# Turned gates ahead of the odd heads, one selection step skipped behind a branch's last sample, and norms in two halves

## The chip, the cores and the metric

The kernel runs on one core of one Trainium2 chip, as one launch. The metric is the device time of an execution in microseconds (us). Before the change three runs took 1676.39, 1676.50 and 1676.73 us; the median is 1676.5 us.

## The reference

The program is one inference step of a hybrid encoder with two layers, in float32. There are 1024 prompt frames (a sequence) and 8 sample requests of 16 frames each with 512 cached positions. In each layer:

```
h = RMSNorm(x);  p = h @ w_in[l]
A: 4 query heads share one K/V head; each query attends to its top-k keys
   by an indexer score  sum_h w[h] * relu(q_idx[h] . k_idx);  k = min(256, L // 4)
B: 4 heads, causal, logits += F[t] - F[s],  F = cumsum(log_sigmoid(...))
C: 4 heads, own chunk of 64 and the 8 chunks before, bias by clipped distance
M: 4 heads, cross attention into 256 memory tokens
x = x + concat(o_A * silu(g_A), o_B * silu(g_B), o_C * silu(g_C), o_M * silu(g_M)) @ w_out[l]
```

The output is RMSNorm(x) by a last gain after both layers, and the new keys and values of every branch.

## The kernel before

Tokens lie in nine tiles of 128: eight of the prompt and one of the samples (`ST_`, 8 requests of 16 frames). A layer projects the tiles unit by unit (a unit is a chunk of `w_in`'s columns for one tile: A1, B1, B2, C1, C2, M1, A2, ...), and between the units attends in *packs*: `(branch, tile, first head, number of heads)` for the prompt, four heads at once or two where there are many keys, and `(branch, "s0".."s3", ...)` for the samples. Every engine walks through one list, written by `program_order()`, and does those steps that are its own, in that order; semaphores hold a step until what it reads is there. So PE, DVE, ACT and the queues each run in program order, and a late step holds all that stands behind it on its engine. A pack's steps are:

- S (PE): scores, queries by keys, into the banks psS. L (DVE, line 1882 or 1884): logits with bias and negated maximum. E (ACT, L1539): exponentials with their sums.
- Z (DVE, L1894 and L1898): the reciprocal of the sums, and the pack's gate columns times it. Its end counts the semaphore `scaled`.
- T (PE, through `turn`, L1061): transposes of the probabilities into psT, for the even heads (hp=0) and, later, the odd heads (hp=1); ACT copies them out (L1548). Between the two, and between T of the odd heads and V, stand matmuls of the projection (L1148).
- V (PE): first the gate columns are turned by transposes into the right half of the accumulator's bank in psX (one for two heads, through `turn`, so also L1061), then the values' matmuls (L1351) go into its left half. ACT copies the turned gate out (L1554), and DVE multiplies (L1916). V waits for the copied probabilities (`pt_act`), for `scaled` and for the bank.
- R and GT (PE): after a branch's last sample pack the samples' results are gathered (L1360) and their gate is turned into psT; DVE multiplies the two (L1922). The next transposes into that half of psT wait for this multiply.

The banks psX are two; `acc_slots` gives every use its bank in the order of the program. Branch A's key selection is a search by bits on DVE: 33 steps "bit" and 32 "rest" of counting scores above a threshold (L1607, TENSOR_SCALAR_CACHE_REDUCE, for all tiles), then for each tile equals, ranks and mask (L1824 to L1836). `select(time)` emits these pieces into B, C and the first part of M as a unit's time allows (`pace`), two or three times per unit.

At a layer's end the output projection (G, L1177, eight matmuls of 256 columns into a psX bank, seven bank uses for two tiles) is added to the residual by DVE (L1716), and the tile's next norm stands among these steps: ACT squares and takes the root, DVE inverts (L1645) and multiplies 128x1024 by the inverse and the gain (L1650; L1630 for half of the very last tile).

Of the kernel before, what the change touches and what calls it, by code (L numbers as in the profile page):

```python
# [22 lines left out]
P = 128  # L23
# [77 lines left out]
def is_sample(pack):  # L101
    return isinstance(pack[1], str)
# [47 lines left out]
def program_order():  # L150
# [85 lines left out]
    def operands():  # L236
        turn_units()
        if gather:
            emit("GT", gather.pop())

    def settle():

        odd_heads()
        exponentials()
        old = pipe.pop()
        if pipe[1]:
            emit("V", pipe[1])
        if old and is_sample(old) and old[2] == PAIRS - 1:
            emit("R", old[0])
            gather.append(old[0])  # L250

    def project(c, t, two_packs=False):

        time = pace[0] / (4 if two_packs else 2)
        select(time)
        if two_packs:
            emit("Pp", c, t, 0, 1)
            operands()
            emit("Pp", c, t, 1, 3)
            odd_heads()  # L260
            select(time)
            add_sums(2)
            emit("Pp", c, t, 3, 4)
            settle()
            advance(queue.pop(0) if queue else None)
            select(time)
            emit("Pp", c, t, 4, 5)
            operands()
            emit("Pp", c, t, 5, 7)
        else:  # L270
            emit("Pp", c, t, 0, 2)
            operands()
            emit("Pp", c, t, 2, 5)
        odd_heads()
        select(time)
        add_sums(2)
        emit("P", c, t)
        if c == "A2":
            to_turn.append((c, t))
        elif c in ("C1", "M1") and t == ST_:  # L280
            emit("Q", (c[0], "s0", 0, 1))
# [25 lines left out]
    for l in range(DEPTH):  # L307
# [94 lines left out]
                queue.append(("A", f"s{j}", j, 1))  # L402

        outs = [("O0", 0), ("O0", 1), ("O1", 0), ("O1", 1), ("O0", 2), ("O1", 2), ("O0", 3), ("O0", ST_), ("O1", 3), ("O1", ST_)]
        to_norm, normed = [], []

        def normalize():
            if to_norm:
                t = to_norm.pop(0)
                emit("norm", t, ahead=1)  # L410
                if last:
                    emit("y", t, ahead=1)
                else:
                    normed.append(t)

        def turn_normed():
            if normed:
# [2 lines left out]
        def multiply(c, p):  # L420

            for n in range(7):
# [4 lines left out]
                if n == 3:  # L427
                    odd_heads()
                if n in (1, 3):
                    normalize()  # L430
                if n >= 5:
                    turn_normed()
            if c == "O1" and p < 2:
# [102 lines left out]
def acc_slots(o):  # L536
# [3 lines left out]
    for l, s in o:  # L540
# [4 lines left out]
        elif s[0] == "V":  # L545
            slot[u], values_since = 1 - latest, True
    return slot


def parts(br):  # L550
# [80 lines left out]
def encoder(nc, d):  # L631
# [3 lines left out]
    with ExitStack() as ctx:  # L635
# [99 lines left out]
        S = Units(sem, "scores", [psS[:, k, :] for k in range(2)], s_uses)  # L735
        T = Units(sem, "turned", [psT[:, k, :] for k in range(2)], t_uses)
        x_slot = acc_slots(order)
        X = Units(sem, "acc", [psX[:, k, :] for k in range(2)], list(x_slot), x_slot)


# [312 lines left out]
        def _(pe):  # L1053
# [16 lines left out]
            for l, s in order:  # L1070
# [218 lines left out]
                elif k == "T":  # L1289
                    p, hp = s[1:]  # L1290
                    pe.wait_ge(*probs.on((p, [i for i in range(heads(p)) if i % 2 == hp][-1])))
                    for g, cols in enumerate(turns(p)):
                        u = (s, g)
                        pe.wait_ge(T.empty(u).sem, T.free(u))
# [34 lines left out]
                elif k == "V":  # L1329
# [8 lines left out]
                    pe.wait_ge(X.empty(s).sem, X.free(s))  # L1338
                    o = X.ap(s)
                    kb = key_tiles(br, t)  # L1340
                    for i in range(0, nh, 2):
                        g = (h0 + i) // 2
                        turn(o[:, W + i // 2 * P:W + (i // 2 + 1) * P], gates(br)[:, t, g * P:(g + 1) * P])
                    for i in range(0, nh, 2):
# [223 lines left out]
        def _(dve):  # L1568
# [42 lines left out]
            for l, s in order:  # L1611
# [20 lines left out]
                elif k == "norm":  # L1632
# [14 lines left out]
                    if u[1][0] == "r" and l < DEPTH and n != ST_:  # L1647
                        dve.wait_ge(*x_saved[n].on("O0", l - 1))
                        dve.wait_ge(*x_saved[n].on("O1", l - 1))
                    v.scalar_tensor_tensor(out=normed_place(l, n), in0=src, scalar=rstd[:, 2, n:n + 1],  # L1650
                                           in1=gain, op0=ALU.mult, op1=ALU.mult).then_inc(normed.sem, 1)
                elif k == "turn":
                    n = s[1]
                    if comes_turned(l, n):
# [667 lines left out]
```

## Time and profile before

| what | us |
|---|---|
| median of three runs | 1676.5 |
| the profiled execution's own time | 1673.46 |
| its span | 1671.7 |
| PE busy in the span | 1646.8 (99%) |
| DVE busy | 1092.6 (65%) |
| ACT busy | 624.0 (37%) |
| POOL busy | 280.9 (17%) |
| PE's granted clock, mean | 0.999 |

The span is the stretch from the first to the last instruction in the trace; the profiled execution's own time is 1.8 us longer, and 3.0 us under the median. PE is busy nearly all the time at a full clock, so the time can be cut only by less work on PE or by fewer waits of PE. The waits of PE by line are the view to begin with; the timelines of PE and DVE show for each wait which instruction stood in front of the one that was waited for.

### The profile page before, as it was taken

The numbers are of one execution on the slowest core, as the hardware profiler recorded it, in microseconds if no ns is written. First come the engines' busy times: TensorE is split into PE (matmuls) and PEld (weight loads), VectorE is DVE, ScalarE is ACT, GpSimd is POOL, SyncE is SP. The second block draws the span as 40 slices with busy tenths as digits, with TensorE's granted clock in tenths as the row PEclk, the third lists the DMA queues.
The fourth block names the chain that finished last, engine by engine and source line by source line (L and its number), as shares of the span: only waits on it lengthen the run. The fifth ranks groups of instructions, "written<-read, shape, count | busy, mean of one in ns | idle before, by whom it ended". The sixth has DMA issues, their size and how long they took to land.

```text
span 1671.7 us, 28349 instructions
## 1 busy us (share of the span) xinstructions
PE 1646.8 (99%) x9815; PEld 1113.6 (67%) x9815; DVE 1092.6 (65%) x2849; ACT 624.0 (37%) x1509; POOL 280.9 (17%) x476
## 2 busy tenths in 40 slices
PE   9999999999999999999999999999999999999998
PEld 4466666766668755688754766666666787556885
DVE  4747888788878433655445288887888783347454
ACT  3632333423344445432134323343333434554311
POOL 1233322100010020023021423220000010201210
PEclk9999999999999999999999999999999999999999
DMA  9443324122132341202251523341233133412031
GB/s 339 159 172 101 130 96 144 40 78 94 64 134 96 95 128 53 82 28 89 102 179 50 172 79 130 93 145 42 79 111 104 73 111 103 123 35 83 1 101 63
DMA packets 46381, 171.32 MB, mean 102 GB/s; under 512 B 11472, under 2 KB 11952, under 8 KB 43040
## 3 DMA queue, kind: packets, MB, share of 16 engines
q1 hardware_dynamic: 29632, 130.68, 23.1%
q0 software_dynamic: 16608, 38.83, 7.1%
q8 instruction: 80, 1.31, 0.3%
q14 instruction: 61, 0.50, 0.1%
HBM read 141.83 MB, written 30.73 MB: 103 GB/s over the span
## 4 chain that ended last, share of the span: by engine, by line
PE 73%; DVE 20%; issue 3%; ACT 1%; DVEq 1%; POOL 1%; ACTq 1%
PE psX L1148 39%; DVE lower L1607 13%; PE psX L1177 10%; PE psT L1061 7%; PE psX L1351 6%; PE psS L1284 5%; DVE work L1884 3%; PE psS L1204 2%; PE psX L1061 1%; ACT gate L1411 1%; DVE gate L1687 1%; PE psX L1326 0%; PE psS L1260 0%; PE psS L1061 0%; PE psS L1253 0%
## 5 line engine op out<-in xcount | busy, mean ns | idle before, releaser
L1148 PE MATMUL psX<-wring,hT 128*128 128x512 f32 (+2 forms) x1504 | 604.5, 545 | 0.0
L1607 DVE TENSOR_SCALAR_CACHE_REDUCE lower<-sc,thr 128x640 uint8<-128x640 f32 (+5 forms) x462 | 407.2, 933 | 17.4 <-issue 9.4
L1148 PEld LDWEIGHTS psX<-wring,hT 128*128 128x128 f32 x1504 | 271.4, 190 | 217.7 <-issue 210.0
L1148 PE MATMUL psX<-hT,wring 128*128 128x256 f32 (+1 forms) x1600 | 327.8, 359 | 0.0
L1548 ACT COPY work<-psT 128x512 f32<-128x512 f32 (+2 forms) x352 | 157.1, 487 | 411.4 <-PE psT L1061 411.1
L1148 PEld LDWEIGHTS psX<-hT,wring 128*128 128x128 f32 x1600 | 274.1, 190 | 31.1 <-issue 2.0
L1539 ACT ACTIVATE work<-work,stat 128x256 f32<-128x256 f32 (+7 forms) x288 | 199.4, 693 | 119.6 <-DVEq L1887 103.3
L1061 PEld LDWEIGHTS psT<-con,work 128*128 128x128 f32 x1080 | 121.8, 141 | 73.7 <-issue 53.5
L1061 PE MATMUL psT<-con,work 128*128 128x128 f32 x1080 | 159.1, 279 | 9.0 <-DVE gate L1922 9.0
L1884 DVE CUSTOM_DVE_ANT_0 work<-psS,bias 128x640 f32<-128x640 f32 (+7 forms) x120 | 86.2, 718 | 37.2 <-issue 22.9
L1932 POOL DMA_DIRECT2D scratch_oscr<-gate x54 | 30.6, 567 | 356.9 <-DVEq L1918 304.9
L1284 PE MATMUL psS<-kv,qT 64*128 64x512 f32 (+3 forms) x384 | 69.9, 482 | 1.5 <-DVE stat L1884 1.5
L1884 DVE CUSTOM_DVE_ANT_0 work<-psS,sc 128x384 f32<-128x384 f32 (+5 forms) x48 | 42.8, 891 | 39.8 <-PE psT L1061 34.9
L1351 PE MATMUL psX<-work,kv 128*64 128x128 f32 x1056 | 68.2, 277 | 0.0
L1351 PEld LDWEIGHTS psX<-work,kv 128*64 128x64 f32 x1056 | 56.7, 137 | 12.8 <-issue 12.3
L1177 PE MATMUL psX<-wring,hT 128*128 128x256 f32 x256 | 58.1, 380 | 0.0
L1716 DVE TENSOR_TENSOR kv<-psX,kv 128x256 f32<-128x256 f32 (+1 forms) x70 | 37.0, 535 | 29.6 <-PE psX L1177 28.7
L1716 DVE TENSOR_TENSOR xr<-psX,xr 128x256 f32<-128x256 f32 (+1 forms) x70 | 36.9, 535 | 28.0 <-PE psX L1177 27.0
L1530 ACT ACTIVATE work<-psS 128x640 f32<-128x640 f32 (+5 forms) x52 | 39.1, 752 | 42.4 <-PE psS L1204 25.8
L1539 ACT ACTIVATION_READ_ACCUMULATOR work<-work,stat 128x1 f32 x288 | 53.7, 187 | 0.0
L1916 DVE TENSOR_TENSOR gate<-psX,gate 128x256 f32<-128x256 f32 (+1 forms) x64 | 22.9, 358 | 46.1 <-ACTq L1556 39.4
L1284 PEld LDWEIGHTS psS<-kv,qT 64*128 64x128 f32 x384 | 32.7, 186 | 30.4 <-issue 24.7
(283 smaller groups left out, 1902.6 us busy)
## 6 DMA issues: line engine op xcount, KB each, us to landing
wring<-in_w SPq DMA_DIRECT2D x16, 2048.0 KB, 8.5
cache<-in_kB SPq DMA_DIRECT2D x16, 512.0 KB, 5.7
cache<-in_vB SPq DMA_DIRECT2D x16, 512.0 KB, 4.8
cache<-in_kC SPq DMA_DIRECT2D x16, 512.0 KB, 6.7
cache<-in_vC SPq DMA_DIRECT2D x16, 512.0 KB, 4.8
scratch_oscr<-gate POOLq DMA_DIRECT2D x54, 128.0 KB, 2.0
hT<-scratch_oscr SPq DMA_DIRECT2D x18, 384.0 KB, 3.0
kv<-in_x SPq DMA_DIRECT2D x9, 512.0 KB, 5.5
```

Source lines behind the costliest of these rows:

```text
L1061: return pe.transpose(out, src, ident)
L1148: mm = pe.matmul(out, lhs, rhs, start=(kt == 0), stop=(kt == KT - 1))
L1177: mm = pe.matmul(X.ap(s)[:, 0:W], lhs[:, kt, :], rhs[:, kt, :], start=(kt == 0), stop=(kt == KT // 2 - 1))
L1204: mm = pe.matmul(S.ap(u)[:, c0:c1], qT[half, h // 2, t * P:(t + 1) * P], kA[half, 0, c0:c1], start=True, stop=True)
L1284: mm = pe.matmul(S.ap((s, hp))[:, at + c0:at + c1], q[half, :], keys[half, k0 + c0:k0 + c1], start=True, stop=True)
L1351: mm = pe.matmul(o[64 * hp:64 * hp + 64, i // 2 * P:(i // 2 + 1) * P], v, turned_buf(hp)[:, at:at + P], start=(b == 0), stop=(b == len(kb) ...
L1530: nc.scalar.activation(index_buf(l, s)[:, 0:L], S.ap(s)[:, 0:L], ACT.Relu).then_inc(S.empty(s).sem, 1)
L1539: nc.scalar.activation(x, x, ACT.Exp, scale=-1.0, bias=stats(p)[:, 0, i:i + 1], accum_out=stats(p)[:, 1, i:i + 1]).then_inc(probs.sem, 1)
L1548: nc.scalar.copy(turned_buf(hp)[:, 512 * g:512 * g + w], T.ap(u)[:, 0:w]).then_inc(T.empty(u).sem, 1)
L1607: v.tensor_scalar(lower[:, at:at + STRIP_L[t]], sc[:, o], thr[:, n:n + 1], 0.0, ALU.is_lt, ALU.add, accum_out=below[:, n:n + 1])
L1716: last = v.tensor_tensor(x, X.ap(s)[:, 0:W].unsqueeze(1).to_broadcast([P, c1 - c0, W]), x, ALU.add)
L1884: last = v.tensor_tensor_reduce(dst, src, b_, -1.0, -NEG, ALU.add, ALU.min, nm)
```

## The change

Three edits. (1) `gates_ahead` finds the packs of the prompt for which no bank of psX is begun between the odd heads' transposes and V; for these, 80 of 88, the turned gates (112 of 128 transposes) are moved from V to just ahead of the odd heads' transposes, and with them the waits for `scaled` and for V's bank. (2) In `project`, the second `select(time)` is left out where the pack that leaves the pipe next is a branch's last sample pack, so that its gathering R follows. (3) Each norm's multiply is two instructions of 512 columns, "norm" and "norm2", and the second is emitted one G later.

PE at tile 2 of branch B, layer 0, from the scores' sample part on: `psT<-con,work` are the transposes of the odd heads, `psX<-con,gate` the turned gates, `psX<-work,kv` the values. Before:

```order
L1148 MATMUL psX<-hT,wring 128x256 x10
L1061 MATMUL psT<-con,work 128x128 x6
L1148 MATMUL psX<-hT,wring 128x256 x6
L1061 MATMUL psX<-con,gate 128x128 x2
L1351 MATMUL psX<-work,kv 64x128 x12
L1284 MATMUL psS<-kv,qT 128x512 x4
```

Now:

```order
L1183 MATMUL psX<-hT,wring 128x256 x10
L1096 MATMUL psX<-con,gate 128x128 x2
L1096 MATMUL psT<-con,work 128x128 x6
L1183 MATMUL psX<-hT,wring 128x256 x6
L1391 MATMUL psX<-work,kv 64x128 x12
L1319 MATMUL psS<-kv,qT 128x512 x4
```

The two turned gates stand ahead of the six odd heads' transposes instead of behind the six projection matmuls; no instruction is added.

DVE behind branch B's last sample pack (within tile 4), layer 0: `work,stat<-psS` are logits (L), `lower,below<-sc,thr` counts of the selection, `gate<-psX,gate` V's multiply, `gate<-psT,gate` R's multiply, the two rows with `stat` at the end Z. Before:

```order
L1884 ISA work,stat<-psS,xr 128x640
L1884 ISA stat 128x1
L1607 TENSOR_SCALAR lower,below<-sc,thr 128x640
L1607 TENSOR_SCALAR lower,below<-sc,thr 128x768
L1607 TENSOR_SCALAR lower,below<-sc,thr 128x640
L1607 TENSOR_SCALAR lower,below<-sc,thr 128x384
L1916 TENSOR_TENSOR gate<-psX,gate 128x128
L1922 TENSOR_TENSOR gate<-psT,gate 128x256
L1894 RECIPROCAL stat<-stat 128x2
L1898 TENSOR_TENSOR gate<-gate,stat 128x128
```

Now:

```order
L1930 ISA work,stat<-psS,xr 128x640
L1930 ISA stat 128x1
L1962 TENSOR_TENSOR gate<-psX,gate 128x128
L1968 TENSOR_TENSOR gate<-psT,gate 128x256
L1940 RECIPROCAL stat<-stat 128x2
L1944 TENSOR_TENSOR gate<-gate,stat 128x128
L1930 ISA work,stat<-psS,bias 128x768
L1930 ISA stat 128x1
L1647 TENSOR_SCALAR lower,below<-sc,thr 128x640
L1647 TENSOR_SCALAR lower,below<-sc,thr 128x768
L1647 TENSOR_SCALAR lower,below<-sc,thr 128x640
L1647 TENSOR_SCALAR lower,below<-sc,thr 128x384
```

The four counts of one "rest" step went from ahead of the two multiplies to behind the next pack's Z and logits. The same happens behind C's last sample pack, and the lag of the selection is not made up: in C and M each piece stands one or two steps later than before, and its last piece (the mask of tile 7) is emitted one unit later.

DVE in the output projection of layer 1, at the second norm there: `xr<-psX,xr` and `kv<-psX,kv` are the residual's adds, `rstd<-rstd` the inverse, `rstd,gate` the norm's multiply. Before:

```order
L1645 RECIPROCAL rstd<-rstd 128x1
L1650 SCALAR_TENSOR_TENSOR xr<-xr,rstd,gate 128x1024
L1716 TENSOR_TENSOR xr<-psX,xr 128x256
L1716 TENSOR_TENSOR kv<-psX,kv 128x256
L1716 TENSOR_TENSOR kv<-psX,kv 128x512
L1716 TENSOR_TENSOR xr<-psX,xr 128x256
```

Now:

```order
L1685 RECIPROCAL rstd<-rstd 128x1
L1690 SCALAR_TENSOR_TENSOR xr<-xr,rstd,gate 128x512
L1762 TENSOR_TENSOR xr<-psX,xr 128x256
L1762 TENSOR_TENSOR kv<-psX,kv 128x256
L1695 SCALAR_TENSOR_TENSOR xr<-xr,rstd,gate 128x512
L1762 TENSOR_TENSOR kv<-psX,kv 128x512
L1762 TENSOR_TENSOR xr<-psX,xr 128x256
```

Two adds of 256 columns, which free a psX bank each, stand between the two halves instead of behind the whole; at other norms it is one add, or none.

```diff
--- before.py
+++ after.py
@@ -238,14 +238,20 @@
         if gather:
             emit("GT", gather.pop())
 
+    def gathers_next():
+
+        old = pipe[-1]
+        return old and is_sample(old) and old[2] == PAIRS - 1
+
     def settle():
 
         odd_heads()
         exponentials()
+        gathers = gathers_next()
         old = pipe.pop()
         if pipe[1]:
             emit("V", pipe[1])
-        if old and is_sample(old) and old[2] == PAIRS - 1:
+        if gathers:
             emit("R", old[0])
             gather.append(old[0])
 
@@ -272,7 +278,8 @@
             operands()
             emit("Pp", c, t, 2, 5)
         odd_heads()
-        select(time)
+        if not gathers_next():
+            select(time)
         add_sums(2)
         emit("P", c, t)
         if c == "A2":
@@ -402,16 +409,26 @@
                 queue.append(("A", f"s{j}", j, 1))
 
         outs = [("O0", 0), ("O0", 1), ("O1", 0), ("O1", 1), ("O0", 2), ("O1", 2), ("O0", 3), ("O0", ST_), ("O1", 3), ("O1", ST_)]
-        to_norm, normed = [], []
-
-        def normalize():
+        to_norm, half_done, normed = [], [], []
+
+        def begin_norm():
             if to_norm:
-                t = to_norm.pop(0)
-                emit("norm", t, ahead=1)
+                half_done.append(to_norm.pop(0))
+                emit("norm", half_done[0], ahead=1)
+
+        def end_norm():
+            if half_done:
+                t = half_done.pop()
+                if not (last and t == ST_):
+                    emit("norm2", t, ahead=1)
                 if last:
                     emit("y", t, ahead=1)
                 else:
                     normed.append(t)
+
+        def normalize():
+            begin_norm()
+            end_norm()
 
         def turn_normed():
             if normed:
@@ -427,7 +444,9 @@
                 if n == 3:
                     odd_heads()
                 if n in (1, 3):
-                    normalize()
+                    begin_norm()
+                if n in (2, 4):
+                    end_norm()
                 if n >= 5:
                     turn_normed()
             if c == "O1" and p < 2:
@@ -547,6 +566,21 @@
     return slot
 
 
+def gates_ahead(o):
+
+    found, open_ = set(), {}
+    for l, s in o:
+        if s[0] == "T" and s[2] == 1:
+            open_[l, s[1]] = False
+        elif s[0] in ("P", "Pp", "G"):
+            begins = s[0] == "G" or (s[0] == "Pp" and s[3] == 0)
+            open_ = {p: begun or begins for p, begun in open_.items()}
+        elif s[0] == "V":
+            if open_.pop((l, s[1]), True) is False:
+                found.add((l, s[1]))
+    return found
+
+
 def parts(br):
     return range(2) if br in "BC" else [None]
 
@@ -735,6 +769,7 @@
         S = Units(sem, "scores", [psS[:, k, :] for k in range(2)], s_uses)
         T = Units(sem, "turned", [psT[:, k, :] for k in range(2)], t_uses)
         x_slot = acc_slots(order)
+        early_gates = gates_ahead(order)
         X = Units(sem, "acc", [psX[:, k, :] for k in range(2)], list(x_slot), x_slot)
 
 
@@ -1289,6 +1324,11 @@
                 elif k == "T":
                     p, hp = s[1:]
                     pe.wait_ge(*probs.on((p, [i for i in range(heads(p)) if i % 2 == hp][-1])))
+                    if hp == 1 and (l, p) in early_gates:
+                        pe.wait_ge(*scaled.on(p))
+                        pe.wait_ge(X.empty(("V", p)).sem, X.free(("V", p)))
+                        for i in range(heads(p) // 2):
+                            turn(X.ap(("V", p))[:, W + i * P:W + (i + 1) * P], gates(p[0])[:, p[1], p[2] * HD + i * P:p[2] * HD + (i + 1) * P])
                     for g, cols in enumerate(turns(p)):
                         u = (s, g)
                         pe.wait_ge(T.empty(u).sem, T.free(u))
@@ -1338,7 +1378,7 @@
                     pe.wait_ge(X.empty(s).sem, X.free(s))
                     o = X.ap(s)
                     kb = key_tiles(br, t)
-                    for i in range(0, nh, 2):
+                    for i in range(0, 0 if (l, p) in early_gates else nh, 2):
                         g = (h0 + i) // 2
                         turn(o[:, W + i // 2 * P:W + (i // 2 + 1) * P], gates(br)[:, t, g * P:(g + 1) * P])
                     for i in range(0, nh, 2):
@@ -1647,8 +1687,14 @@
                     if u[1][0] == "r" and l < DEPTH and n != ST_:
                         dve.wait_ge(*x_saved[n].on("O0", l - 1))
                         dve.wait_ge(*x_saved[n].on("O1", l - 1))
-                    v.scalar_tensor_tensor(out=normed_place(l, n), in0=src, scalar=rstd[:, 2, n:n + 1],
-                                           in1=gain, op0=ALU.mult, op1=ALU.mult).then_inc(normed.sem, 1)
+                    v.scalar_tensor_tensor(out=normed_place(l, n)[:, 0:512], in0=src[:, 0:512], scalar=rstd[:, 2, n:n + 1],
+                                           in1=gain[:, 0:512], op0=ALU.mult, op1=ALU.mult)
+                elif k == "norm2":
+                    n = s[1]
+                    _, src = tile_of(l, n)
+                    v.scalar_tensor_tensor(out=normed_place(l, n)[:, 512:D], in0=src[:, 512:D], scalar=rstd[:, 2, n:n + 1],
+                                           in1=gain[:, 512:D], op0=ALU.mult, op1=ALU.mult)
+                    dve.drain().then_inc(normed.sem, 1)
                 elif k == "turn":
                     n = s[1]
                     if comes_turned(l, n):
```

## Rows read from the trace of the kernel before

**Rows 1.** The page: busy us of each engine, share, instructions.
```profile
PE 1646.8 (99%) x9815; PEld 1113.6 (67%) x9815; DVE 1092.6 (65%) x2849; ACT 624.0 (37%) x1509; POOL 280.9 (17%) x476
```

**Rows 2.** Waits of PE: line, waited for, total us, times, longest us.
```profile
PE psT L1061 <- DVE gate L1922: 9.0, 4, 2.5
PE psX L1177 <- DVE kv L1716: 2.2, 2, 1.1
PE psX L1177 <- DVE xr L1716: 2.1, 4, 1.0
...
PE psS L1284 <- DVE stat L1884: 1.5, 4, 0.5
```

**Rows 3.** Timeline, layer 0, last sample of B: start, us, instruction, [idle before].
```profile
251.57 0.66 PE L1061 MATMUL psT<-con,work 128*128 128x128 f32 x4
254.35 0.33 PE L1061 MATMUL psT<-con,work 128*128 128x128 f32 x1 [2.12 <-DVE gate L1922]
252.33 0.61 DVE L1607 TENSOR_SCALAR_CACHE_REDUCE lower<-sc,thr 128x384 uint8<-128x384 f32 x1
253.10 0.29 DVE L1916 TENSOR_TENSOR gate<-psX,gate 128x128 f32<-128x128 f32 x1
253.87 0.42 DVE L1922 TENSOR_TENSOR gate<-psT,gate 128x256 f32<-128x256 f32 x1 [0.49 <-issue]
250.55 0.24 ACT L1554 COPY gate<-psX 128x128 f32<-128x128 f32 x1
```

**Rows 4.** Timeline at the odd heads of tile 2, branch B, layer 0.
```profile
200.36 0.82 PE L1061 MATMUL psT<-con,work 128*128 128x128 f32 x6
201.01 1.46 PE L1148 MATMUL psX<-hT,wring 128*128 128x256 f32 x6
200.75 0.43 DVE L1898 TENSOR_TENSOR gate<-gate,stat 128x256 f32<-128x256 f32 x1
```

**Rows 5.** Timeline at the odd heads of tile 2, branch C, layer 0.
```profile
395.57 0.82 PE L1061 MATMUL psT<-con,work 128*128 128x128 f32 x6
396.80 0.42 DVE L1898 TENSOR_TENSOR gate<-gate,stat 128x256 f32<-128x256 f32 x1
```

**Rows 6.** Timeline of PE at two late score products, branches B and C, layer 0.
```profile
238.72 1.35 PE L1284 MATMUL psS<-kv,qT 64*128 64x512 f32 x8 [0.48 <-DVE stat L1884]
433.96 1.09 PE L1284 MATMUL psS<-kv,qT 64*128 64x512 f32 x3 [0.51 <-DVE stat L1884]
```

**Rows 7.** Timeline of PE at a turned gate and at a sample's values, layer 0.
```profile
203.60 0.38 PE L1061 MATMUL psX<-con,gate 128*128 128x128 f32 x2
203.92 1.53 PE L1351 MATMUL psX<-work,kv 128*64 128x128 f32 x24
235.13 1.88 PE L1148 MATMUL psX<-wring,hT 128*128 128x512 f32 x4
236.94 1.08 PE L1326 MATMUL psX<-cache,work 128*32 128x128 f32 x32
```

**Rows 8.** Timeline at the odd heads of tile 2, branch M, layer 0.
```profile
550.46 0.43 DVE L1898 TENSOR_TENSOR gate<-gate,stat 128x256 f32<-128x256 f32 x1
551.16 0.60 PE L1061 MATMUL psT<-con,work 128*128 128x128 f32 x4
554.48 0.42 DVE L1916 TENSOR_TENSOR gate<-psX,gate 128x256 f32<-128x256 f32 x1 [2.89 <-ACTq L1556]
```

**Rows 9.** Timeline, layer 1: output projection, and the one half norm at the end.
```profile
1597.64 1.56 PE L1177 MATMUL psX<-wring,om 128*128 128x256 f32 x6 [1.15 <-DVE kv L1716]
1609.76 1.53 PE L1177 MATMUL psX<-qT,mK 128*128 128x256 f32 x6 [1.01 <-DVE kv L1716]
1606.95 2.32 DVE L1650 SCALAR_TENSOR_TENSOR xr<-xr,rstd,gate 128x1024 f32<-128x1024 f32 x1
1606.93 1.26 POOL L2044 TENSOR_TENSOR om<-hT,lower 128x512 f32<-128x512 f32 x1 [0.18 <-issue]
1667.86 0.75 DVE L1630 SCALAR_TENSOR_TENSOR kv<-kv,rstd,gate 128x512 f32<-128x512 f32 x1
```

## The prediction

> **What bounds the kernel now.** The page comes first: PE is busy 1646.8 us of a span of 1671.7, with DVE at 65% [rows 1]. The edits neither add nor remove a matmul, so what they can change is the 25 us in which PE does nothing, and what they may add to it. The second view is the list of PE's waits [rows 2]. Its largest entry is 9.0 us in four waits of transposes (line 1061) for DVE's multiply at line 1922, the gathered samples' results by their gate. Then come waits of the output projection for the residual's adds (line 1716) and four of scores for logits (line 1884), 1.5 us together. The third view is the timelines of PE and DVE side by side, which tell what DVE did instead. At the largest wait, PE's fourth transpose begins about 251.9 and the next one at 254.35, after 2.12 us idle; DVE was in counts of the selection until 252.94, then in V's multiply (253.10), then in the awaited one (253.87) [rows 3]. The gate copy that V's multiply needs had ended on ACT at 250.79. So DVE's order, not its data, made PE wait.
>
> **Selection.** The step that is skipped is those four counts, of which the last is in rows 3; they ran from 249.79 to 252.94, 3.3 us with the gap. Without them V's multiply is free to start behind ACT's copy, about 250.85, and ends 251.14. The multiply of line 1922 began 0.48 us behind it before; so it ends at 251.14 + 0.48 + 0.42 = 252.04, or sooner. The transposes want it at about 252.07 (254.35 less the 2.28 from the start that an unheld transpose would have had). That wait goes to about nothing. In the other three places the multiply stands behind counts likewise (layer 0 C, layer 1 B and C; idle 2.54, 1.84, 2.54), and there too ACT's copy had been made over 2 us before. A wait costs about 0.16 more than its idle time, since unheld matmuls overlap by that much in the trace: six transposes take 0.82 from 200.36, yet the next matmul starts at 201.01, 0.17 before their end [rows 4]. So the term is 9.04 + 4 x 0.16 = 9.7 us; from below, 0.8 may stay at each place if the multiply needs its full distance behind ACT's copy twice over, which leaves 6.5.
>
> The pieces come later by one step through C. Each is 3 to 4 us of DVE (counts of 0.61 us and up), so that DVE reaches its logits and Z in tiles 0 to 4 of C earlier. There the scores wait 0.51 us for logits in layer 0 [rows 6] and 0.22 in layer 1: both go, -0.7.
>
> **Gates ahead.** The 112 transposes are the same. What could be gained or lost is the change of PE's tile shape. Two gate turns and the first values start 0.32 apart [rows 7], that is 0.11 for the first and 0.21 for the second: 0.09 to 0.10 is the change to 128x64 tiles. Where values stand directly behind projection matmuls, as after the move, four matmuls of 0.43 start 1.81 before the sample's values [rows 7], 4 x 0.43 + 0.09. So the change costs the same behind a projection as behind a gate turn, and the move itself is worth 0. Bounds: if each turn into another bank cost 0.06 more ahead of the odd heads, 112 of them are +6.7; if V starts at once where `pt_act` still is late by 0.07 (ten places in A), -0.7. I take -0.3 for A and nothing else.
>
> What the move adds is the wait for `scaled`. Behind it on PE stand the odd heads' transposes, the projection, V and all else, so each us of it is a us of the end unless a later wait absorbs it. Before, Z had the whole of the odd heads and the projection behind it as slack. At tile 2 of B PE begins the odd heads at 200.36, while Z's product ends at 201.18 [rows 4]: 0.82 late, plus 0.06 from a DVE end to the start it releases (254.29 to 254.35, rows 3). Fourteen of the 80 packs are late so: tiles 2 and 3 of B, 1 to 3 of C, 0 and 1 of M, in both layers, 10.9 us summed, or 11.8 with the latency; the worst is tile 2 of C, 395.57 against 397.22 [rows 5]. Elsewhere Z ends 0.3 to 5 us in time. The bank of V is no second wait: what reads it last on DVE stands ahead of Z.
>
> The sum of 11.8 is not what I take, for three reasons. In B DVE runs from step to step without waiting for PE; when PE is late once by 0.88 at tile 2, tile 3 (0.34 late) is in time. So B costs its largest, 0.88, and in layer 1 (0.94 apart) 1.00; then the later wait of scores, 0.48 [rows 6] and 0.26, is absorbed. Net +0.40 and +0.74: **+1.1**. In C the skipped piece brings Z forward by over 3 us, more than the 1.66: **0**. In M the pieces are others than before: ahead of tile 0's Z there is one product pair less (about -2.4), from there to tile 1's Z about +0.9, to tile 2's about +1.6, since the last tiles' masks now come between. So tiles 0 and 1 become timely, and tile 2, which had 0.27 (550.89 against 551.16, rows 8), and where Z also waits for exponentials, comes out some 0.25 late. Behind it DVE idled 2.89 us [rows 8] and again at tile 3, which takes up the rest. **+0.5** for both layers, between 0 and +3.
>
> **Norms.** In the output projection PE idles 1.15 and 1.01 us for adds that stand behind a norm's 128x1024 multiply [rows 9], and 0.3 to 0.4 in three more places. A half takes 0.75 [rows 9] against 1.28 for the whole, so that an add in between comes 0.53 earlier: -0.53 of the 1.15, -0.34, -0.38 and -0.31 where the whole wait goes. The 1.01 stands behind a multiply of 2.32 us, which ran beside POOL's sum of 1.26 [rows 9]; if it stretched in proportion, its first half takes 1.36 and frees the add 0.96 sooner; if POOL holds back the first half alone, it frees it hardly sooner. I take 0.65, nearer to the stretch, since nothing else in the rows shows a full stop. Sum -2.2, with the overlap -2.4; bounds 0 and -3.2. The second half adds about 0.2 us of DVE per norm, where DVE waits for PE anyway.
>
> The 2.32 us are also where a rule speaks against the halves. The Trainium skill (page "SBUF — State Buffer", section "Who interferes with whom") states that DVE and GpSimd share a pair of ports as an exclusive lock, held for a whole instruction. The row agrees in that the multiply ended 1.04 us later than its like, with POOL started 0.02 before it; by the rule the first half would stand still until POOL is through at 1608.19, and the wait of 1.01 stay nearly whole: the sum would be 0.6 smaller.
>
> **Sum.** -9.7 - 0.7 - 0.3 + 1.1 + 0.5 - 2.4 = -11.5 us. From the profiled execution's 1673.46 that gives 1662.0; the median of the runs lies 3.0 above that execution, so 1676.5 - 11.5 = **1665.0**.
>
> **The rivals.**
> - *Half of the gathering wait stays* (0.13): the multiply follows ACT's copy or the second gathering operand late, 0.8 us at each place, and M costs its 3. For it: the 0.48 between the two multiplies in rows 3, whose cause the view calls issue. Against it: DVE stands there with a step less to do, so the pair can start as soon as PE and ACT have delivered. 9.7 becomes 6.5, M +3: -5.8, 1670.7.
> - *Every late Z is paid* (0.09): DVE gets no earlier in C and M, and each wait stands alone: +11.8 in place of +1.6, -9.7 - 0.3 - 2.4 + 11.8 with the scores' waits absorbed, about -0.6 to -1.3: 1675.5, no change. Against it: DVE's order in C has a piece less ahead of each Z.
> - *DVE, not PE, is the bound where the selection runs* (0.06): this is the slower side. The piece that no longer stands in PE's way is done later, and PE, which now arrives 9.7 us sooner, meets DVE at the next wait for `scaled`. Then the 9.7 come back as waits there, on top of the 11.8: -9.7 + 9.7 + 11.8 - 2.4 - 0.7 = +8.4, 1684.9. It is slower than before once the waits at `scaled` exceed some 13 us. For it: DVE's pieces run on without a gap in B and C up to tile 4. Against it: behind tile 4 Z is 4 us in time, and DVE idles 2.89 in M [rows 8], so that there is room to catch up.
> - *The move does not do what it says* (0.10): turns gain nothing and cost at their new place, the +6.7 above: 1671.7. For it: the trace of before has no turn into psX between transposes into psT. Against it: transposes and projections alternate between psT and psX at their plain distance [rows 4].
>
> **The numbers.** The forecast has 0.62; its own range is 1663 to 1669: -13.2 with M at 0, A at -0.7 and the norms at -3.2; -7 with M at 2.5 and the norms at 0. About 0.2% (3.4 us) is what a measurement here can tell from no change: faster is below 1673.1, slower above 1679.9. Faster then has the forecast, the first rival and most of the last: 0.84. Same has the second and a rest of the last: 0.10. Slower: 0.06. The range from 1662 to 1672 takes in the first rival and most of the last, with 1 us below for the small waits that no term counts, and leaves out the second and third.
>
> **What would show it.** Right: line 1922's successor has vanished from PE's waits or is under 1 us in all; in its place PE's turned gates wait for Z (now line 1944) once per layer in B, by 0.9 to 1.0, and by a few tenths in M; none in C; scores' waits for logits are below 0.5 in all; waits on the adds are about 2 us, not 4.3 plus; the turned gates keep 0.11 each. Wrong: waits for line 1944 at many packs of C or M, above all more than 3 us in all; turned gates further apart than 0.11; the gathering wait still over 0.5 at a place; DVE finishing the selection later than PE's need of it in A, which would show as a wait of A's scores.

## The result, and the profile after

The changed kernel takes 1661.17 us (median of 1660.78 to 1662.27), against 1676.45 us before: a ratio of 0.991, interval 0.9893 to 0.9927. That is 15.3 us less; 11.5 were forecast, and the time lies 0.8 below the range. The profiled execution took 1661.03 us with a span of 1659.2, which is 12.4 less than the profiled execution of before and 1.0 below the 1662.0 forecast for it. So there are two differences to explain, and the larger one is not in the two traces: between the profiled execution and the median of before lay 3.0 us, and after the change there is 0.1.

First the page of the changed kernel, busy time per engine, answering to [rows 1]. The span fell by 12.4 (1671.65 to 1659.25) while PE's busy time fell by 3.1 only:

```profile
PE 1643.7 (99%) x9815; PEld 1111.8 (67%) x9815; DVE 1099.6 (66%) x2866; ACT 623.2 (38%) x1509; POOL 280.9 (17%) x476
```

PE did not get less work, it has the same 9815 matmuls; idle time of PE went. Its waits, answering to [rows 2] (line, what it waited for, total us, times, longest):

```profile
...
PE psX L1096 <- DVEq L1946: 1.6, 2, 0.8
PE psX L1212 <- DVE xr L1762: 1.5, 2, 1.0
PE psX L1212 <- DVE kv L1762: 1.1, 2, 0.6
PE psX L1096 <- issue: 1.0, 2, 0.6
PE psX L1212 <- POOLq L2091: 0.3, 1, 0.3
...
```

The entry of 9.0 us for the gathering multiply is gone, and so are the 1.5 us of scores that waited for logits. New are waits of turned gates (psX, line 1096), named by the profile as for DVE's sequencer or as issue: these are the waits for Z, 2.6 us in four places. The entries left out (scores for ACT, 1.9, and two more, 1.7 and 0.2) are the same before and after. The adds (line 1762) were 4.3 and are 2.6.

The place of [rows 3], the last sample pack's gathering in B of layer 0, PE and then DVE:

```profile
251.59 0.77 PE L1096 MATMUL psT<-con,work 128*128 128x128 f32 x5
252.20 1.89 PE L1183 MATMUL psX<-hT,wring 128*128 128x256 f32 x8
...
250.49 0.29 DVE L1962 TENSOR_TENSOR gate<-psX,gate 128x128 f32<-128x128 f32 x1 [1.28 <-ACTq L1596]
250.91 0.42 DVE L1968 TENSOR_TENSOR gate<-psT,gate 128x256 f32<-128x256 f32 x1
```

All five transposes now run in one go from 251.59. V's multiply starts at 250.49 behind ACT's copy, the awaited one ends at 251.33 (250.91 + 0.42), and PE never meets it.

The place of [rows 4], tile 2 of B in layer 0:

```profile
200.91 0.41 PE L1096 MATMUL psX<-con,gate 128*128 128x128 f32 x2 [0.82 <-DVEq L1946]
201.16 0.82 PE L1096 MATMUL psT<-con,work 128*128 128x128 f32 x6
...
200.30 0.43 DVE L1944 TENSOR_TENSOR gate<-gate,stat 128x256 f32<-128x256 f32 x1
```

Z's product ends at 200.73 (200.30 + 0.43), PE begins the gates at 200.91 after 0.82 us idle. From the end of the product to PE's start are 0.18 us, not the 0.06 that I had taken from another pair. A drain of DVE stands between Z's product and the count of `scaled`; in the pair of the prediction the multiply counts the semaphore itself.

Tile 2 of M, answering to [rows 8]:

```profile
545.79 0.41 PE L1096 MATMUL psX<-con,gate 128*128 128x128 f32 x2 [0.38 <-issue]
...
545.18 0.43 DVE L1944 TENSOR_TENSOR gate<-gate,stat 128x256 f32<-128x256 f32 x1
```

Here PE was idle 0.38 us by the row. Laid matmul by matmul over the trace of before, the odd heads of this tile lost 0.57 us, those of tile 3 another 0.26.

The multiply that had taken 2.32 us [rows 9], in halves, with the adds, the waiting PE and POOL:

```profile
1595.36 1.78 DVE L1690 SCALAR_TENSOR_TENSOR xr<-xr,rstd,gate 128x512 f32<-128x512 f32 x1
1597.06 0.41 DVE L1762 TENSOR_TENSOR kv<-psX,kv 128x256 f32<-128x256 f32 x1
1597.56 0.75 DVE L1695 SCALAR_TENSOR_TENSOR xr<-xr,rstd,gate 128x512 f32<-128x512 f32 x1
...
1597.62 1.97 PE L1212 MATMUL psX<-qT,mK 128*128 128x256 f32 x8 [0.47 <-DVE kv L1762]
...
1595.32 1.26 POOL L2090 TENSOR_TENSOR om<-hT,lower 128x512 f32<-128x512 f32 x1 [0.18 <-issue]
```

The first half took 1.78 us, which is 1.03 more than the second half's 0.75; the whole had taken 1.04 more than its like. POOL's sum of 1.26 ran beside it both times. PE's wait went from 1.01 to 0.47.

The following table sums the steps in PE's starts between the two traces, each matmul's start after less that of its twin before ("aligned traces").

| term | forecast | aligned traces |
|---|---|---|
| waits for the gathering multiply (four) | -9.7 | -2.29 - 2.70 - 2.00 - 2.70 = -9.7 |
| scores in C | -0.7 | -0.58 - 0.29 = -0.9 |
| waits for Z in B, less the score waits absorbed | +1.1 | +0.36 + 0.68 = +1.0 |
| M | +0.5 | +0.50 + 0.51 = +1.0 |
| V's start in C's last tiles and in A | -0.3 | -0.33 - 1.0 = -1.3 |
| norms, with a step of +0.35 at one other sum of the output projection | -2.4 | -1.06 - 0.99 = -2.1 |
| start of the program | 0 | -0.3 |
| sum | -11.5 | -12.4, with 0.1 of small drifts |

### The profile page after: what moved, and what is told of

It is laid out like the page before. It is cut to its first block, busy times and chain, and to the rows that moved or that the text cites. A ratio compares the mean times of both kernels' runs of the same rounds, so it can differ in the third digit from the quotient of the medians.

```text
span 1659.2 us, 28383 instructions
## 1 busy us (share of the span) xinstructions
PE 1643.7 (99%) x9815; PEld 1111.8 (67%) x9815; DVE 1099.6 (66%) x2866; ACT 623.2 (38%) x1509; POOL 280.9 (17%) x476
## 4 chain that ended last, share of the span: by engine, by line
PE 88%; DVE 7%; issue 1%; ACT 1%; ACTq 1%; DVEq 0%; POOLq 0%
PE psX L1183 48%; PE psX L1212 10%; PE psT L1096 9%; PE psS L1319 7%; PE psX L1391 7%; DVE lower L1647 4%; PE psS L1239 2%; PE psX L1366 1%; DVE work L1930 1%; PE psX L1096 1%; PE psS L1295 1%; ACT gate L1451 1%; PE psS L1259 0%; PE psS L1096 0%; PE psS L1288 0%
## 5 line engine op out<-in xcount | busy, mean ns | idle before, releaser
L1183 PEld LDWEIGHTS psX<-wring,hT 128*128 128x128 f32 x1504 | 271.9, 191 | 217.1 <-issue 209.5
L1212 PEld LDWEIGHTS psX<-wring,hT 128*128 128x128 f32 x256 | 47.9, 190 | 7.2 <-issue 1.3
```

Of the source, the lines that this page charges most:

```text
L1183: mm = pe.matmul(out, lhs, rhs, start=(kt == 0), stop=(kt == KT - 1))
L1212: mm = pe.matmul(X.ap(s)[:, 0:W], lhs[:, kt, :], rhs[:, kt, :], start=(kt == 0), stop=(kt == KT // 2 - 1))
```

## The experiments

Each was timed in turns with before; ratios are to before on the same chip, with the 95% interval. The mean granted clock of each execution is given with its time.

**Both kernels again** (no edit).

> The kernel before, unchanged, to find what its median holds that its profiled execution did not: 1676.5 against 1673.5 us, while the changed kernel's profiled execution (1661.03) lies at its median (1661.17). Theory 1 (the 3.0 us belong to single executions of before, from some wait that varies; the edits are worth the 12.4 us that the two traces differ by): the ratio to before is 1.000 and a new profiled execution comes out anywhere from 1673.5 to 1676.7; aligned with the first trace, matmul by matmul, it shows the extra time at one or two places. Theory 2 (the 3.0 us lie outside the trace, as a start or end that before has and the changed kernel lacks): the span stays 1671.7 and the time 1676.5. Theory 3 (another chip or another day): the medians of before move by some 3 us from one set of runs to the other, and both kernels with it.

Measured: 1676.59 us, ratio 0.9996 (0.9987 to 1.0006). Its profiled execution took 1676.61 with a span of 1674.8. Laid over the first trace of before it keeps within 0.3 us from 20 us on up to the gathering in B of layer 1, and then loses 1.67 us there and 1.68 in C of layer 1. PE at the first of the two places:

```profile
1082.96 0.33 PE L1061 MATMUL psT<-con,work 128*128 128x128 f32 x1 [1.82 <-DVE gate L1922]
1083.13 3.58 PE L1148 MATMUL psX<-hT,wring 128*128 128x256 f32 x8
```

Eight matmuls of 256 columns took 3.58 us, 0.43 each; in the first trace they took 0.216. The stretches around it, with the busy time of each engine (instructions), then the granted clock, DMA share and GB/s; behind the three stretches of this trace, the middle one of the first trace:

```profile
1080.00:1083.00 3.00, 1.18 (x11) 0.61 (x7) 2.63 (x8) 0.58 (x1) 0.60 (x1) 1.00 0.00 0
1083.00:1086.50 3.50, 3.50 (x10) 2.68 (x11) 2.68 (x8) 0.27 (x1) 0.00 (x0) 0.53 0.02 5
1086.50:1090.00 3.50, 3.50 (x21) 3.15 (x20) 2.27 (x6) 0.37 (x1) 0.55 (x1) 0.99 0.10 37
```

```profile
1083.00:1086.50 3.50, 3.46 (x18) 3.05 (x19) 2.60 (x8) 0.64 (x2) 0.44 (x1) 1.00 0.02 5
```

The granted clock is 1.00 up to 1083, with PE idle 1.8 of the 3 us, then 0.53 over 3.5 us, that is nearly all at the lower of the two levels (1.2 GHz of 2.4), and 0.99 again. In the first trace it is 1.00 throughout, behind the same wait. So a wait here can be followed by a stretch at half the clock, which costs 1.7 us more, and it happens in some executions and places only. Of the 32 executions of before in this set, seven had a mean clock of 0.996 (mean time 1679.2), sixteen 0.997 (1676.8), eight 0.998 (1675.9) and one 0.999 (1674.5): 1.6 us for 0.001, that is about one fall of 1.7 (0.001 of 1675 us). The first profiled execution, with 0.999, had none of it; the usual one, with 0.997, takes 2 to 3 us more than those at 0.999, about two falls. Theory 1 holds. Theory 2 falls, since the span is longer with the time. Theory 3 falls by the medians of before, which were 1676.45 in the first set and are 1676.59 and 1677.27 here.

> The changed kernel, unchanged, beside before on one chip. Theory 1: the difference of medians is between 12.4 and 15.3 us and the aligned traces differ by 12.4 plus whatever before's varying wait adds. Theory 2: 15.3 in medians, 12.5 in spans. Theory 3: the difference is 12.4 wherever both run on the same chip (ratio 0.9926), as against 15.3 (0.9909).

Measured: 1662.42 us, ratio 0.9915 (0.9901 to 0.993), mean clocks 0.999 or 1.000 in all four executions. The difference in medians is 14.9 us. The interval reaches the 0.9926 of theory 3, so this run by itself does not put 12.4 out; the medians of before do, together with the third run of the changed kernel below. The four executions spread over 4.2 us without any fall of the clock. The profiled one, 1665.11, is 4.1 longer than the first trace of the changed kernel, 3.0 of that in the first 70 us, where scores waited for ACT:

```profile
65.08 1.56 PE L1239 MATMUL psS<-kA,qT 64*128 64x512 f32 x8 [1.71 <-ACTq L1550]
```

So the start of the program differs from execution to execution too, and the first trace of the changed kernel had a short one.

**PE kept busy in the wait.** Before, ahead of the transposes' wait where the earlier use of that half of psT is R:

```diff
+old = T.prior(u)
+if old and old[1][0] == "R" and p[0] in "BC":
+    use = ("P", p[0] + "1", 7)
+    pe.wait_ge(X.empty(use).sem, X.free(use))
+    for i in range(16):
+        turn(X.ap(use)[:, i % 4 * P:(i % 4 + 1) * P], ident)
 pe.wait_ge(T.empty(u).sem, T.free(u))
```

> Before, with 16 transposes of the identity put on PE just ahead of the four waits for the gathering multiply (B and C, both layers), into the psX bank that the next projection opens afresh. They are 16 x 0.109 = 1.75 us in waits of 2.0 to 2.7, so the waits keep their length but PE is idle for 0.3 to 1 us in them instead of 1.8 to 2.5. In a new trace of before, PE's clock stood at half behind two of these four waits, eight to fifteen matmuls at 0.43 in place of 0.216, 1.5 us lost each time. Theory clock (the idle stretch makes the clock fall, and a fall behind some of the four waits is the 3 us that separate before's median from its first profiled execution): the mean granted clock goes from 0.997 to 0.999 or 1.000 and the time falls by 2.5 to 3.5 us (ratio 0.9979 to 0.9985), with the waits as long as before. Rival (the clock falls for another reason, as the half-used array ahead of the waits, or the 3 us lie elsewhere): no change, or slower by what the transposes add.

Measured: 1671.85 us, ratio 0.9972 (0.996 to 0.9984), 5.3 us faster with 64 transposes more. Five of six executions had a mean clock of 0.999 or 1.000 and one 0.998, where the sixteen of before beside them had 0.996 to 0.998. PE at the same place in layer 1:

```profile
1080.75 1.91 PE L1061 MATMUL psX<-con 128*128 128x128 f32 x16
1082.76 0.33 PE L1061 MATMUL psT<-con,work 128*128 128x128 f32 x1
1082.92 1.90 PE L1148 MATMUL psX<-hT,wring 128*128 128x256 f32 x8
```

The awaited transpose starts at 1082.76, against 1083.04 in the first trace (the trace's later part runs 0.3 early from a score wait), so the wait has its old length; the eight matmuls behind it take 1.90. What is left of the wait as idle time, by the list of waits:

```profile
PE psT L1061 <- DVE gate L1928: 2.0, 3, 0.8
```

This settles the cause of the falls: the waits are as long as before, only the idleness in them is gone, and with it, by the mean clocks, nearly all stretches at the lower clock. The gain was larger than the 2.5 to 3.5 expected, and not all of it is the clock. That shows where the mean clock is the same, 0.999 or 1.000: before has four such executions in all its sets, 1673.46 to 1675.20 (mean 1674.4), this kernel five here, 1671.30 to 1673.34 (mean 1671.9). So some 2.5 of the 5.3 us are not the clock, and some 3 are. Against the first trace of before, which had no fall either, the new trace is 1.4 us shorter. Of that, 1.1 lie at one place in the output projection of layer 1, where two sums, on POOL and on DVE, run beside each other; in the trace of before:

```profile
1536.56 2.35 POOL L2033 TENSOR_TENSOR cache<-wring 128x1024 f32<-128x1024 f32 x1 [74.93 <-DMA wring<-in_w]
1537.07 2.38 DVE L1705 TENSOR_TENSOR lower<-sc,hT 128x512 f32<-128x512 f32 x1
```

and with PE kept busy:

```profile
1535.12 2.35 POOL L2039 TENSOR_TENSOR cache<-wring 128x1024 f32<-128x1024 f32 x1 [73.73 <-DMA wring<-in_w]
1536.82 1.21 DVE L1711 TENSOR_TENSOR lower<-sc,hT 128x512 f32<-128x512 f32 x1
```

The data came 1.4 us sooner here, POOL began sooner, and DVE's sum took 1.21 us; in the thirteen other traces of this case it took 2.24 to 2.89. Whether this comes with the edit or by chance no run tells.

**The selection alone.** Before, with

```diff
-        select(time)
+        if not gathers_next():
+            select(time)
```

> Before, with the skipped selection step alone. The aligned traces give 9.7 us for the gathering multiply's waits and 0.9 for C's score waits. Theory clock: the clock's fall behind those waits goes too, so 10.6 + 3 = 13 to 14 us faster (ratio 0.9917 to 0.9922) and a mean clock of 0.999 or 1.000. Rival (the waits cost what they show): 10.6 us, ratio 0.9937. If the gates ahead were needed for the gain, less than 8 us.

Measured: 1662.86 us, ratio 0.9915 (0.9901 to 0.9928), 14.3 us faster, clocks 0.999 or 1.000. Laid over the first trace of before, which had no fall of the clock, its trace is only 10.3 us shorter: 2.32, 2.70, 2.00 and 2.70 are the four gathering waits, 1.6 score waits and small steps, and the start took 1.1 longer. Of the other 4 us some 3 are the clock: at 0.999 or 1.000 the two kernels differ by 11.6 (1674.4 against 1662.8 on average), 2.7 less than in the medians. The rest is about what the start took longer. PE at the gathering in B of layer 0 has no idle time left:

```profile
252.63 0.77 PE L1092 MATMUL psT<-con,work 128*128 128x128 f32 x5
253.24 1.89 PE L1179 MATMUL psX<-hT,wring 128*128 128x256 f32 x8
```

This one edit gives nearly all of the change.

**The gates alone.** Before, with the function `gates_ahead` and the changed T and V:

```diff
+        early_gates = gates_ahead(order)
...
-                    for i in range(0, nh, 2):
+                    for i in range(0, 0 if (l, p) in early_gates else nh, 2):
```

> Before, with the turned gates ahead and nothing else. Theory A (each late Z costs no more than the next wait of PE absorbs: in B and C the waits for logits and then for the gathering multiply stand behind it and shrink by as much): within 0.5 us of before, and the wait for the gathering multiply about 9.0 less 0.9, 1.0 and twice 1.7 minus what the scores' waits take, so 5 to 7 us; M costs about 1.5 in all, A gives 1.0. Rival B (every late Z is paid): 14 waits, +11.8 us. If the gates by themselves gain, 1 us or more faster.

Measured: 1675.04 us, ratio 0.9991 (0.9982 to 1.0000). PE's waits (psT for the gathering multiply, psX the gates for Z):

```profile
PE psT L1091 <- DVE gate L1963: 4.8, 4, 1.6
PE psX L1091 <- DVEq L1941: 4.6, 6, 0.9
...
PE psX L1091 <- issue: 2.2, 4, 0.7
```

Theory A holds in its mechanism, though not in the time: 2.2 us faster than before is what it had named as a sign of a gain. Some 6.8 us of waits for Z have come in ten places, and the gathering waits have shrunk from 9.0 to 4.8, the longest from 2.5 to 1.6. Over the first trace of before, B and C of either layer come out even or up to 0.4 us shorter, M costs 2.3 us (1.5 expected) and A gives 0.7. Its trace as a whole is 3.2 us longer, 1.5 of that in the first 70 us, ahead of any pack. That its median is still 2.2 below before's agrees with the clock: 0.999 or 1.000 in all eleven executions, so the falls are gone with the shorter waits.

**The gates undone.** The changed kernel, with

```diff
-        early_gates = gates_ahead(order)
+        early_gates = set()
```

> The changed kernel with the turned gates back in V; the skipped selection step and the halves of the norms stay. From the aligned traces of before and after: the gates ahead cost 0.36 and 0.68 us net in B (a wait for Z at tile 2, less a score wait that it absorbs), 0.5 in M of each layer, and give back 0.3 in C and 1.0 in A, where V's change of tile shape now runs beside a late copy of the probabilities. Theory A (the waits at tile 2 of B and 2 and 3 of M are a price of this edit alone): 0.7 us faster than the changed kernel, and PE's waits for Z are gone. Rival B (the gates ahead are a part of the gain): slower than the changed kernel by 1 us or more. Rival C (they do nothing): within 0.3.

Measured: 1661.51 us, ratio 0.9906 (0.989 to 0.9921), 0.9 faster than the changed kernel beside it. No wait for Z is left; scores wait for logits again in B. Theory A has the sign and the size, but 0.9 us lie within what four executions of each can tell. The traces say the same: behind the first 70 us the one without the gates ahead is 0.7 us shorter than the first trace of the changed kernel. So with the selection step skipped, the gates ahead as a whole are no part of the gain.

**The norms alone.** Before, with the two halves and their places:

```diff
                 if n in (1, 3):
-                    normalize()
+                    begin_norm()
+                if n in (2, 4):
+                    end_norm()
```

> Before, with the norms in two halves alone. From the aligned traces 2.1 us in the two output projections: ratio 0.9988. Its clock stays at 0.997, since the gathering waits stay. Rival (the halves gain nothing that the next add does not take back): ratio 1.000.

Measured: 1675.03 us, ratio 0.9987 (0.9978 to 0.9996), with mean clocks from 0.996 to 0.999. Its trace shows two falls of the clock, one in C of layer 1, as in the second trace of before, and one at a third of the four places, B of layer 0:

```profile
256.41 0.33 PE L1095 MATMUL psT<-con,work 128*128 128x128 f32 x1 [2.12 <-DVE gate L1967]
256.57 2.70 PE L1182 MATMUL psX<-hT,wring 128*128 128x256 f32 x8
259.49 2.83 PE L1182 MATMUL psX<-hT,wring 128*128 128x256 f32 x9
...
1281.09 3.20 PE L1182 MATMUL psX<-hT,wring 128*128 128x256 f32 x8
```

Behind the wait of 2.12 us the first matmuls run at 0.22 each, and within the eight of the second row the distance goes to 0.43. In the two traces of before this place was at full clock. The last row is the place in C, whose eight matmuls take 1.9 at the full clock. So three of the four waits have been seen with a fall behind them and without; behind C of layer 0 no trace has one, and behind no other wait does it stand in any of the fourteen traces.

**Selection undone, norms undone, and a version without the late gates** (in the changed kernel: the plain second select; whole norms at their old place; `gates_ahead` without the tiles at which Z was late).

The first two put lines of before back; the third is

```diff
-            if open_.pop((l, s[1]), True) is False:
+            if open_.pop((l, s[1]), True) is False and s[1][:2] not in (("B", 2), ("M", 2), ("M", 3)):
```

> The changed kernel with the second select back at its place, so the selection's order is as before; gates ahead and halves of norms stay. Theory (the selection step is the edit that does the work, 9.7 us of waits and 3 to 5 of clock behind them; the late Z then are paid in C too, but shorten the gathering waits from 9 to about 5 us, so that the clock stays up): about as the gates alone less 2 us for the norms, 2.5 to 4.5 us faster than before, ratio 0.9973 to 0.9985, mean clock 0.999. Rival (the gates ahead carry a good part of the 15 us): 6 us or more faster than before.

Measured: 1673.39 us, ratio 0.9984 (0.9974 to 0.9993), clocks 0.999 or 1.000, 3.0 us faster than before. As the theory has it, the waits for Z are 6.9 us in ten places and the gathering waits 5.2; the rival is out.

> The changed kernel with whole norms at their old place. Theory (the halves are worth the 2.05 us that the aligned traces show, whatever else is changed): 2 us slower than the changed kernel, ratio to before 0.9927. Rival (halves only shift the wait to the next add): the same as the changed kernel.

Measured: 1663.69 us, ratio 0.9924 (0.9911 to 0.9937), 2.0 us slower than the changed kernel beside it (1661.71). The halves keep their 2 us whatever else is changed.

> The changed kernel, with the turned gates left in V for tile 2 of B and tiles 2 and 3 of M, the packs at which PE waited for Z. Theory (those waits are the whole price of the move, and elsewhere it gives 1.3 us in A and C): 2.5 us faster than the changed kernel, about 0.7 to 2 faster than with all gates in V (ratio to before 0.989 to 0.990). Rival: the waits come back at the next pack (tile 3 of B, tile 1 of M), and it is as fast as the changed kernel.

Measured: 1659.43 us, ratio 0.9896 (0.9882 to 0.9909), 17.7 us faster than before; the changed kernel was not in this set. One wait for Z is left in its list:

```profile
PE psX L1096 <- issue: 0.4, 1, 0.4
```

> The version with the gates of tile 2 of B and tiles 2 and 3 of M left in V, again, beside the changed kernel in one set of runs. Its trace is 2.3 us shorter than the changed kernel's, so 2 to 3 us faster; if its first result owed something to the chip's state, within 1 us.

Measured: 1659.37 us, ratio 0.9900 (0.9886 to 0.9914), against the changed kernel in the same set:

> The changed kernel again, as the yardstick for the three others: 1661 to 1663 us, ratio to before 0.991 to 0.9915, mean clock 0.999 or 1.000 in every execution, since no gathering wait is left.

Measured: 1661.71 us, ratio 0.9912 (0.9899 to 0.9924). The version without the late gates is 2.3 us faster than the changed kernel beside it, and the fastest of all. Its two traces are 2.3 and 1.8 us shorter than the first trace of the changed kernel. Against the gates undone (0.9906) the ratios 0.9896 and 0.9900 are 1.0 to 1.7 us better, which the intervals do not separate. The rival is right at one place: of the 1.0 us saved at tile 2 of B in layer 0, 0.55 came back at tile 3, whose gates were left ahead. In M nothing came back.

## Why the prediction was wrong

The mechanism of the waits was right, as the table shows: the four waits for the gathering multiply went whole, the late Z of B were paid once and absorbed the score waits, none was left in C, the halves gave 2. The traces differ by 12.4 where 11.5 were worked out; that the sum is so near owes something to luck, since M, A and C's last tiles were off by 0.5 to 1.0 in opposite directions.

What failed is the step that goes from the execution to the median: "the median of the runs lies 3.0 above that execution, so 1676.5 - 11.5". It carries 3.0 us as if they belonged to every kernel. They belonged to the waits that the change removes: behind a wait for the gathering multiply PE often runs some 3 us at half the clock, and the profiled execution was one in which it did not. The term of the sum that is too small with it is the selection's, -9.7: by itself the edit measured -14.3 us, of which 10.3 show in its trace, 9.7 of them as waits for the gathering multiply, and some 3 are the clock, put at nothing in the sum. A PE kept busy in these waits recovers 5.3 with the waits as long as before, of which some 3 are the clock. With the 3.0 us alone the forecast would have been 1662.0, the lower end of the range; the rest, 0.8, is in the terms. The row that could have told it was the gap itself: a profiled execution 3.0 us under three runs that lie within 0.4 us of each other is not a typical one, and my text worked from it without asking why.

The edits by themselves measured -14.3, -2.2 and -2.1, which adds up to more than the 14.6 to 15.3 of all three. The falls of the clock, some 3 us, go with the selection alone and also with the gates alone, whose waits for Z shorten the gathering waits, so that sum has them twice.

The smaller terms. Where A's values stand right behind the projection, V starts 0.07 to 0.12 us sooner in most packs; that the change of tile shape now runs beside a late copy of the probabilities is how I read it, and not tested. I took -0.3 for A, and A and C's last tiles gave -1.3. M cost 1.0, not 0.5: the time from the end of Z to PE's start is 0.18 us, not 0.06, and tile 3 of M was late in layer 0. The norms gave 2.05 of 2.4: the add that waits behind the contended multiply was freed 0.54 sooner, not 0.65, and at 1540 of the trace of before a product waited 0.35 more, behind DVE's sum beside POOL, which took 2.67 us in place of 2.38. That is the place at which the traces differ from each other anyway, so this 0.35 is no work of the halves.

On the contended multiply the rule of the Trainium skill (page "SBUF — State Buffer", section "Who interferes with whom") comes out nearer than the stretch: half the columns lost 1.03 us, as much as the whole had, so POOL's work costs a fixed stop and not a share. The wait of 1.01 did not stay whole, though, as I had it by that rule: what DVE still has to do after the stop is half as many columns, so the half ended 0.56 us behind POOL's sum and the whole 1.08.

The rivals. Half of the gathering wait stayed: no, none of it. Every late Z is paid: not in the changed kernel; without the skipped step (`gates_only`) ten of the fourteen are waited for, 6.8 us of the 11.8, but in B and C the gathering waits behind them shrink as much. DVE as the bound: no; the list of waits has none for Z in B or C behind tile 4, as the idle time there had promised. (This rival's sum is +8.7 as it is written; the +8.4 has A's -0.3 in it.) The move costs in itself: no, turned gates keep 0.11 each at their new place.

## What to carry to other kernels

A wait of PE can cost more than its length (here 1.7 us more behind waits of 1.8 to 2.5): look at the matmuls behind it, and at the granted clock there, in more than one execution. Before a sum is made against a profiled execution, ask why it differs from the median; the difference may sit in the very waits that the change takes away. And where a step is put ahead of another on a full engine, leave it behind at the few places where its input is late: here three tiles in each of the two layers cost 2.3 us together.

## What the runs showed of the hardware

- Behind a wait in which PE was idle 1.8 to 2.5 us, some 3 us of matmuls ran at the lower clock, in some executions and at some of four like places. In the kernel with the gates alone, whose longest such wait was 1.6 us, the mean clock was 0.999 or 1.000 in all eleven executions.
- With the same waits filled by transposes, the matmuls behind them ran at the upper level, and the median fell by 5.3 us.
- From the end of a DVE product to the start on PE that it released were 0.18 us at Z, and 0.06 at the gathering multiply.
- A DVE multiply with two operands in SBUF lost 1.03 to 1.04 us beside a POOL sum of 1.26 us, whether it had 512 columns or 1024.
